# Two transformer blocks on one core: eight modulation tiles summed on VectorE, and the pattern count moved into the softmax's bias

**Profile.** How to read it: one execution, slowest core, us unless ns; L and a number is a source line. 1 busy time by engine, 2 the same in 40 slices (tenths; PEclk the granted TensorE clock), 3 DMA queues, 4 the chain that set the end, 5 groups by cost and what they waited for, 6 DMA issues and landing times.

```text
span 1593.5 us, 17862 instructions
## 1 busy us (share of the span) xinstructions
PE 1238.2 (78%) x7618; PEld 690.5 (43%) x7618; DVE 438.1 (27%) x918; ACT 229.5 (14%) x458; POOL 143.8 (9%) x143
## 2 busy tenths in 40 slices
PE   7999999999999999987666565566566666656556
PEld 4775579998888789842111111111111111111111
DVE  4636756775443477320000000000000000000001
ACT  2225522232103331120000000000000000000001
POOL 1100046650000031000000000000000000000000
PEclk9999999999999999999877877887887787888788
DMA  9886765457953334789999999999999999999997
GB/s 386 235 269 272 300 264 212 165 181 298 413 184 133 132 110 185 308 343 429 427 429 429 428 428 428 429 429 428 428 428 429 427 429 429 428 427 429 429 428 305
DMA packets 53414, 545.29 MB, mean 342 GB/s; under 512 B 5884, under 2 KB 7932, under 8 KB 14300
## 3 DMA queue, kind: packets, MB, share of 16 engines
q1 hardware_dynamic: 47724, 521.69, 80.8%
q0 software_dynamic: 3200, 18.43, 2.9%
q10 hardware_dynamic: 2416, 4.07, 0.7%
HBM read 539.97 MB, written 4.19 MB: 341 GB/s over the span
## 4 chain that ended last, share of the span: by engine, by line
PE 50%; DMA 41%; DVE 3%; another core or an unknown queue 3%; ACT 1%; issue 1%; SPq 1%; DVEq 0%; ACTq 0%
DMA arena<-in_exp_w_dram 18%; DMA tok<-in_exp_w_dram 12%; DMA ring<-in_exp_w_dram 9%; PE L L1945 8%; PE L L2110 7%; PE X L2329 6%; PE L L2057 5%; PE L L1787 4%; PE X L2357 3%; PE X L2004 3%; PE L L1798 2%; PE L L2229 2%; PE L L1930 2%; DMA ring<-in_w_ada_dram 2%; PE L L2370 1%
## 5 line engine op out<-in xcount | busy, mean ns | idle before, releaser
L2329 PE MATMUL X<-arena,side 128*32 128x512 f32 x1280 | 196.2, 744 | 120.5 <-DMA arena<-in_exp_w_dram 120.4
L2329 PEld LDWEIGHTS X<-arena,side 128*32 128x32 f32 x1280 | 39.9, 123 | 270.3 <-DMA arena<-in_exp_w_dram 195.5
L1621 DVE TENSOR_TENSOR side<-side,X 128x512 f32<-128x512 f32 x16 | 11.0, 688 | 498.0 <-ACT side L977 498.0
L2329 PE MATMUL X<-ring,side 128*32 128x512 f32 x512 | 85.3, 799 | 65.2 <-DMA ring<-in_exp_w_dram 65.2
L2357 PE MATMUL X<-ring,side 128*32 128x512 f32 x512 | 81.3, 767 | 49.2 <-DMA ring<-in_exp_w_dram 49.2
L2110 PE MATMUL L<-tok,ring 128*128 128x256 f32 x448 | 99.4, 379 | 0.3 <-ACT tok L813 0.3
L2110 PEld LDWEIGHTS L<-tok,ring 128*128 128x128 f32 x448 | 84.3, 190 | 13.9 <-issue 3.1
L641 POOL TENSOR_TENSOR side<-side 128x256 f32<-128x256 f32 x16 | 9.9, 616 | 870.4 <-DVE side L1631 807.6
L1626 DVE TENSOR_TENSOR side<-X,side 128x512 f32<-128x512 f32 x16 | 11.1, 692 | 281.3 <-PE X L2357 281.3
L977 ACT ACTIVATE side<-X 128x512 f32<-128x512 f32 x16 | 9.6, 597 | 514.5 <-PE X L2329 514.5
L2057 PE MATMUL L<-arena,ring 128*128 128x256 f32 x352 | 77.4, 379 | 0.3 <-DVE arena L1361 0.3
(11 more groups left out here) (402 smaller groups left out, 1656.2 us busy)
## 6 DMA issues: line engine op xcount, KB each, us to landing
arena<-in_exp_w_dram SPq DMA_DIRECT2D x96, 2048.0 KB, 50.1
ring<-in_exp_w_dram SPq DMA_DIRECT2D x64, 2048.0 KB, 50.1
ring<-in_w_in_dram SPq DMA_DIRECT2D x34, 1024.0 KB, 5.3
more<-in_exp_w_dram SPq DMA_DIRECT2D x15, 2048.0 KB, 49.8
tok<-in_exp_w_dram SPq DMA_DIRECT2D x15, 2048.0 KB, 49.2
ring<-in_w_ada_dram SPq DMA_DIRECT2D x24, 1024.0 KB, 9.0
ring<-in_w_up_dram SPq DMA_DIRECT2D x22, 1024.0 KB, 4.9
arena<-in_ada_w_dram POOLq DMA_DIRECT2D x15, 1024.0 KB, 10.1
```

The lines of the kernel that those rows point to most:

```text
L2329: last = MM(X[CAP * j:CAP * j + CAP, w, :], xe[:, k % 2, k // 2, :], v, start=(k == 0), stop=(k == KT - 1))
```

**Starting point.**

| what | value |
|---|---|
| time, median of three | 1596.66 us |
| profiled execution, its own time | 1595.29 us |
| its span | 1593.5 us |
| TensorE, VectorE, ScalarE, GpSimd busy, share of the span | 78%, 27%, 14%, 9% |
| TensorE busy, 100 to 130 us, 130 to 160, 160 to 190 | 29.71, 29.73, 27.80 us |
| VectorE busy in the same stretches | 5.61, 23.21, 20.41 us |
| ScalarE busy in the same stretches | 5.51, 20.16, 21.50 us |
| share of the transfer engines, same stretches | 0.75, 0.79, 0.96 |
| granted TensorE clock, same stretches | 1.00 each |
| ScalarE copy of turned probabilities, heads A | 576 ns each |

**Computes.**

```python
shift1, scale1, gate1, shift2, scale2, gate2 = split(silu(c) @ w_ada + b_ada, 6)   # six vectors of 1024
p = modulate(rms_norm(x, norm1_g), shift1, scale1) @ w_in
# heads A (8): three dilated windows, (128, 1), (512, 4), (2048, 16), mixed by their logsumexp;
#   together: weight of a key = count(patterns that hold it) * exp(score + bias), then normalised
# heads B (4): softmax(q1 k1 + bias) - lam * softmax(q2 k2 + bias), then subln
x = x + gate1 * (concat(a, b) @ w_out)
x = x + gate2 * ffn(modulate(rms_norm(x, norm2_g), shift2, scale2))
```

**Change tried.** The eight `w_ada` tiles of the second pair of vectors leave the ring. GpSimd loads them into free buffers during the first projection, VectorE multiplies each by its column of silu(c) and adds it up (`first_add`), and TensorE folds the sum over the partitions once (`mod_fold(1)`). The remaining eight units are multiplied in every second attention step. The constant input holds the logarithm of the count, with -1e30 where no pattern holds a key; it is added to the bias of heads A. The exponential of heads A then yields its sum itself, VectorE divides, and ScalarE's two scalings in a step of heads A go away.

```diff
-    u = [("ada", i) for i in range(8)] + [("win", i) for i in range(12)] + [("ada", i) for i in range(8, 24)]
+    u = [("ada", i) for i in range(8)] + [("win", i) for i in range(12)] + [("ada", i) for i in range(16, 24)]
...
+    logcnt = np.where(cnt > 0.5, np.log(np.maximum(cnt, 1.0)), -1e30)
...
+        first_wide = (more[:, 256:2304], at(8, 2048), at(78, 2048), more[:, 256:2304], at(20, 2048), at(32, 2048), more[:, 256:2304], at(40, 2048))
+        first_sum = hc.rearrange("p k t -> p (k t)")
...
             pool.wait_ge(S["slot7_landed"], 16)
-            load(hc[:, :, :], a["p_ctx"], "ctx_landed")
+            def first_load(j):
+                pool.dma_start(first_wide[j], a["w_ada"][0, j * P:j * P + P, 2048:4096]).then_inc(S[f"first{j % 4}_landed"], 16)
+            for j in range(3):
+                first_load(j)
...
+            again(pool, "first_summed", 1)
+            first_load(3)
+            reached(pool, "filt_ready")
+            first_load(4)
...
+            pool.wait_ge(S["HF_done"], 8)
+            pool.wait_ge(S["HN_done"], 2)
+            for j in (5, 6, 7):
+                again(pool, "first_summed", j - 2)
+                first_load(j)
+            pool.wait_ge(S["ada_folded"], 1)
+            load(hc[:, :, :], a["p_ctx"], "ctx_landed")
...
+                    again(act, "first_summed", 3)
                     act.dma_start(biasW[:, :, :], ...)
...
                     for i in range(2):
-                        if isb: ...
+                        A(sE[:, b, i, :], sS[:, b, i, :], ACT.Exp, bias=nmx[:, 2 * b + i:2 * b + i + 1],
+                          accum_out=zs[:, 2 * b + i:2 * b + i + 1]).then_inc(S["exp_ready"], 1)
-                if 1 <= p <= NP_:
+                if 9 <= p <= NP_:
...
-                    for i in range(2 if q < 8 else 1):
-                        last = A(sC[:, b, i, :], sC[:, b, i, :], ACT.Copy, scale=rz[:, 2 * b + i:2 * b + i + 1])
+                    A(sC[:, b, 0, :], sC[:, b, 0, :], ACT.Copy, scale=rz[:, 2 * b:2 * b + 1]).then_inc(S["probs_scaled"], 1)
...
             def unmask_bias():
-                link(V.tensor_scalar(at(62, T + P), cntW[:, :], 0.5, -1.0, ALU.is_lt, ALU.mult))
-                for h in range(NHA):
-                    last = V.scalar_tensor_tensor(biasW[:, h, :], at(62, T + P), 1e30, biasW[:, h, :], ALU.mult, ALU.add)
+                link(V.tensor_tensor(biasW[:, 0:NHA, :], biasW[:, 0:NHA, :], cntW.unsqueeze(1).broadcast_to([P, NHA, T + P]), ALU.add))
...
+            def first_add(j):
+                again(dve, f"first{j % 4}_landed", 16 * (j // 4 + 1))
+                if j:
+                    again(dve, "first_summed", j)
+                    done(V.scalar_tensor_tensor(first_sum, first_wide[j], csil[:, j:j + 1], first_sum, ALU.mult, ALU.add), "first_summed")
+                else:
+                    done(V.tensor_scalar(first_sum, first_wide[j], csil[:, j:j + 1], None, ALU.mult), "first_summed")
...
             head_inverse(0)
+            for j in range(3):
+                first_add(j)
             head_scales(0)
             filter_halves(0)
+            first_add(3)
             filter_halves(1)
+            for j in range(4, KT):
+                first_add(j)
             head_inverse(1)
             unmask_bias()
             head_scales(1)
...
+                link(V.reciprocal(rz[:, 2 * b:2 * b + 2], zs[:, 2 * b:2 * b + 2]))
...
                     for i in range(2):
-                        last = V.tensor_tensor_reduce(sC[:, b, i, :], sE[:, b, i, :], cntW[:, w0:w0 + T], 1.0, 0.0, ...)
+                        inv = V.tensor_scalar(sC[:, b, i, :], sE[:, b, i, :], rz[:, 2 * b + i:2 * b + i + 1], None, ALU.mult)
...
-            mod_products(8)
-            mod_products(9)
+            mod_fold(1)
+            mod_products(16)
             for p in range(17):
                 if p + 2 < 16:
                     scores(p + 2)
-                if p < 14:
-                    mod_products(10 + p)
+                if p < 14 and p % 2 == 0:
+                    mod_products(17 + p // 2)
                 if p < 16:
                     turn_probs(p)
-                if p == 8:
+                if p == 4:
                     mod_columns(1)
                 if p >= 1:
                     pv(p - 1)
```

More of the change, by code:

```diff
@@ L91 @@
          "up_top": ("qk_inv", 2), "up_right": ("max_ready", 16), "up_corner": ("qk_ready", 8),
-         "up_copied": ("qk_raw", 8), "ada2_landed": ("counts_landed", 16)}
+         "up_copied": ("qk_raw", 8), "ada2_landed": ("counts_landed", 16), "first0_landed": ("ctx_landed", 0), "first1_landed": ("router_landed", 0),
+         "first2_landed": ("masks_landed", 0), "first3_landed": ("dft_landed", 0), "first_summed": ("xT_done", 4)}
 CHAIN_OF = {step: chain for chain, steps in CHAINS.items() for step in steps}
 def units_of():
-    u = [("ada", i) for i in range(8)] + [("win", i) for i in range(12)] + [("ada", i) for i in range(8, 24)]
+    u = [("ada", i) for i in range(8)] + [("win", i) for i in range(12)] + [("ada", i) for i in range(16, 24)]
     u += [("wout", i) for i in range(4)] + [("ada2", m) for m in NORM2_FILL]
@@ L170, in constants @@
     sel = np.concatenate([sel, (np.arange(P)[:, None] % 32 == np.arange(NE + 1)[None, :]).astype(f)], axis=1)
-    return {"k_sel": sel, "k_sq0": sq0, "k_sq": sq.transpose(1, 0, 2), "k_oh": oh, "k_cnt": cnt.astype(f),
+    return {"k_sel": sel, "k_sq0": sq0, "k_sq": sq.transpose(1, 0, 2), "k_oh": oh, "k_logcnt": logcnt.astype(f),
             "k_dft": dft, "k_z": z.T, "k_win": win.reshape(P, TT, C)}
@@ L367, in mod_rows @@
                 return X[:, 1, :], HI[:, 1, 0, :]
-            return (L[:, 2, :], modrA) if g < 3 else (X[:, 1, :], modrB)
+            return (L[:, 4 - g, :], modrA) if g < 3 else (X[:, 1, :], modrB)
         csil = small[:, 0:8]
@@ L568, in _ @@
             pool.wait_ge(S["slot7_landed"], 16)
-            load(hc[:, :, :], a["p_ctx"], "ctx_landed")
+            def first_load(j):
+                pool.dma_start(first_wide[j], a["w_ada"][0, j * P:j * P + P, 2048:4096]).then_inc(S[f"first{j % 4}_landed"], 16)
+            for j in range(3):
+                first_load(j)
             load(dftE[:, :, :, :], a["k_dft"][:, 0:2, :, :], "dftE_landed")
-            load(cntW[:, :], a["k_cnt"], "counts_landed")
+            load(cntW[:, :], a["k_logcnt"], "counts_landed")
             reached(pool, "filt_abs")
@@ L678, in copy_mod_rows @@
             def copy_mod_rows(g):
-                if g == 4:
-                    act.wait_ge(S["ada_folded"], 1)
+                if g in (1, 4):
+                    act.wait_ge(S["ada_folded"], 1 if g == 1 else 2)
                 else:
@@ L723, in raw @@
                     return
+                if u == 4:
+                    again(act, "first_summed", 2)
                 A(qk[:, u, :, :].rearrange("p m t -> p (m t)"), L[:, j % 4, :], ACT.Copy).then_inc(S["qk_raw"], 1)
@@ L759, in context_squares @@
                 act.wait_ge(S["unit_done"], upos[("win", 11)] + 1)
-                act.wait_ge(S["ctx_landed"], 16)
+                act.wait_ge(S["ctx_landed"], 48)
                 sq = A(hn[:, 2 * i:2 * i + 2, :], hc[:, 2 * i:2 * i + 2, :], ACT.Square)
@@ L767, in _ @@
                 if p < NP_:
-                    isb, b = p >= 8, p % 2
+                    b = p % 2
                     act.wait_ge(S["max_ready"], p + 1)
@@ L782, in _ @@
                     act.wait_ge(S["inv_ready"], q + 1)
-                    for i in range(2 if q < 8 else 1):
-                        last = A(sC[:, b, i, :], sC[:, b, i, :], ACT.Copy, scale=rz[:, 2 * b + i:2 * b + i + 1])
-                    last.then_inc(S["probs_scaled"], 1)
+                    A(sC[:, b, 0, :], sC[:, b, 0, :], ACT.Copy, scale=rz[:, 2 * b:2 * b + 1]).then_inc(S["probs_scaled"], 1)
                 if p >= 2:
@@ L792, in _ @@
                     A(pT[:, q % 2, 0:n, :].rearrange("p a b -> p (a b)"), PTB[:, 0:n * P], ACT.Copy).then_inc(S["probs_copied"], 1)
-                if p in (6, 15):
-                    copy_mod_rows(1 if p == 6 else 2)
+                if p in (2, 15):
+                    copy_mod_rows(1 if p == 2 else 2)
                 if 10 <= p < 14:
@@ L1096, in unmask_bias @@
                 dve.wait_ge(S["counts_landed"], 16)
-                link(V.tensor_scalar(at(62, T + P), cntW[:, :], 0.5, -1.0, ALU.is_lt, ALU.mult))
-                for h in range(NHA):
-                    last = V.scalar_tensor_tensor(biasW[:, h, :], at(62, T + P), 1e30, biasW[:, h, :], ALU.mult, ALU.add)
-                link(last)
+                link(V.tensor_tensor(biasW[:, 0:NHA, :], biasW[:, 0:NHA, :], cntW.unsqueeze(1).broadcast_to([P, NHA, T + P]), ALU.add))
             def filter_halves(o):
@@ L1177, in pair_inverse @@
             def pair_inverse(p):
-                isb, b, t = p >= 8, p % 2, (p % 8) % 2
-                w0 = P * (1 - t)
+                isb, b = p >= 8, p % 2
                 dve.wait_ge(S["exp_ready"], 2 * p + 2)
```

(30 more changed lines are left out.)

**Outcome.** Run time went up by 0.71%.

The kernel after takes 1607.42 us (median of six, 1606.54 to 1609.91), the kernel before beside it 1596.06 us: a ratio of 1.0071, 95% interval 1.0061 to 1.0082. It is 11.4 us slower; the forecast was 1593.2 us.

A forecast was written before the change was run, and what follows sets the result against it. TensorE was taken to bound the attention steps at 2.80 us, with gains passing whole through the closing expert-weight stream. The sum was 1596.7 - 4.3 (attention) + 0.8 (late tiles) = 1593.2 us, between 1589.0 and 1597.3.

The forecast's parts named there:

- about 0.8 us for the late tiles: Before attention: the last sum, loaded beside the bias, may hold the second head norm by a microsecond or so; 0.8 us added.
- 4.3 us of gain in attention: Attention: fourteen steps at about 2.5 instead of 2.75 us save 3.5 us; a softmax starting without scaling saves about 0.8.
- 17.92 us of idle time: VectorE before attention: idle time expected to hold most of the sums after the first three, at most 2.7 us each.
- The strongest way to a slower kernel: Before attention: late loads share engines with ring and bias, last sum 7 us late, scores held; 1600 us; slower 0.11.
- the softmax's loop: Attention steps: without a product TensorE has 1.81 us of work, so scores, maximum, exponentials and copy hold steps near 2.5 us.
- the old gap of 7.41 us: VectorE before attention: idle time in the kernel before, expected to hold the first three sums, at most 2.7 us each.
- A shift of attention's end: After attention: a gain moves the start of the closing expert-weight stream and passes through whole to the kernel's end.

**Why the prediction was wrong.**

**The main cause.** The kernel became 11.4 us slower since five of the eight tiles that moved to GpSimd's loads, numbers 3 to 7, arrive late: VectorE waited 9.1, 0.2, 9.9, 3.2 and 3.2 us for them. They land just where the bias load and the ring (the eight slots through which the other weights stream) want the same transfer engines. In VectorE's program the sums of these tiles stand ahead of the second norm of queries and keys (the second head norm), which attention waits for. With the bytes of the five tiles cut to 64 columns each and all waits and sums kept, the kernel took 1595.30 us, 1.2 us under the kernel before and within the uncertainty; with only the last three cut, 1598.61 us. So the last three tiles cost 9.2 us and tiles 3 and 4 another 3.3 us. No run left the tiles whole and moved their sums behind the head norm.

**The step that failed: about 0.8 us for the late tiles.** The prediction's sum was 4.3 us of gain in attention less 0.8 us for late tiles. It saw that the last three tiles are loaded after the filter spectra and beside the bias, and let the last sum hold the second head norm by a microsecond or so. Measured, the term is 12.5 us (9.2 + 3.3). The head norm began at 136.63 us for 126.93, 9.7 us late. The term was mis-sized because the tiles' landing was never estimated: VectorE's 17.92 us of idle time was set against at most 2.7 us a sum, and what fills that time are waits of 9.9, 3.2 and 3.2 us for the transfers. Three loads of 1 MB issued from 112.3 to 113.9 us took 11.0, 15.9 and 20.5 us to land. The stretch's spare transfer time could have been read before: from 100 to 130 us the engines were already 75% busy.

**What the tiles do to the bias load was not in the sum at all.** The bias landed 33.2 us after its issue, for 14.5 before, and VectorE waited 4.3 us for it after the sums and the head norm were done. With one head of bias in place of twelve the kernel took 1603.00 us: 6.5 us of the loss stayed, and 4.8 went. That split is rough, since the tiles too landed about 3 us earlier beside the smaller bias load. The Trainium skill, page "DMA: Bandwidth & Descriptors", section "Issuing engines are not separate DMA queues", says that transfers begun by ScalarE, SyncE or GpSimd run on the same 16 engines and interleave. The traces agree: the bias is ScalarE's transfer, the tiles are GpSimd's, and the bias took 33.2 us with three whole tiles beside it and 23.4 us with 64 columns of each.

**Tile 3 was overlooked.** Its buffer comes free only after the first sum, it took 20.3 us to land, and VectorE's sum of it stands ahead of the second half of the filter spectra, for which TensorE waited 2.7 us. After this wait the granted clock was 0.50 from 110 to 112 us, the level of 1.2 GHz; in the kernel before it was at 2.4 GHz throughout. It was back at 1.00 from 114 us on. The 3.3 us fit the wait and the clock together, but no run takes the two apart, nor tile 3 from tile 4.

**The strongest way to a slower kernel was the right one, and too small.** That rival, set beside the forecast, named the late loads, the shared engines and the held head norm, at 1600 us for sums that end 7 us late. Measured were sums 9.7 us late, a bias behind them, and 1607.42 us. It stood at a chance of 0.11.

**The gain of 4.3 us in attention did not come either.** TensorE lost seven of the fourteen products of 0.99 us in the steps, and the attention stage, with the five tiles cut, still took 45.8 us for 46.0, of which about 1 us is a lower clock at its end; in the kernel after it took 44.65 us. The prediction put the new bound into the softmax's loop, near 2.5 us in each of fourteen steps. That could not hold in the seven steps that keep a product, where TensorE alone has 2.80 us of work: one took 2.81 us. The step without a product took 2.66 us, and for another reason: TensorE's value product waits for VectorE's copy of an older one out of PSUM, and that copy stood behind the next maxima, about 0.75 us too late. With the copy ahead of the maxima one such step took 1.82 us, attention 41.8 us, and the kernel (five tiles cut) 1591.79 us, 3.9 us under the kernel before. Part of the rest is the softmax: TensorE then waits 4.2 us for ScalarE's copies.

**What was right.** The sums themselves: 1.19 us for the first, 2.35 us for the others, the first three inside the old gap of 7.41 us with 1.40 us to spare. By the prediction's own bound, 3 x 2.7 = 8.1 us, they would not have fitted, so a part of this was luck. The joined logarithm costs nothing: alone on the kernel before it took 1595.47 us, 1.0 us less and within the uncertainty. A shift of attention's end does go through to the end of the kernel: 11.2 us at the output projection, 11.4 us in the time.

**What to carry to other kernels.**

Idle time of an engine is room for its own work, not for the loads that feed it: size the landing of each moved load from rows of the stretch where it will run, with every other load there (here 11 to 25 us for 1 MB, with the transfer engines 75% busy before anything was added), and see what stands behind it in program order. When work is taken from the engine that bounds a loop, ask which wait it was hiding: a short copy queued behind a longer instruction of the same engine can give most of the gain back (here attention took 45.8 us with it and 41.8 us without), and changing their order is cheap.

**What the runs showed of the hardware that was not expected.**

A transfer's landing depended on its neighbours at least as much as on its size. The bias load of 2304 KB landed after 14.5, 14.9, 21.2, 23.4 and 33.2 us in five kernels, and a twelfth of it, 192 KB, still took 10.2 us beside three whole tiles. The load of tile 3 took 20.3 us with 1024 KB and 15.4 us with 32 KB. That the bias took 21.2 us even where five tiles were cut to 64 columns goes with a ring that ran late: its first load behind `w_in` was issued at 82.74 us for 77.88, and in the first 14.5 us beside the bias it moved 3.5 MB for 2.2 in the kernel before. Tiles 0 to 2, loaded whole ahead of it, may be why; no run cuts those.

A sum over 128x2048 float32 that multiplies by a column and adds a second tensor took 2.35 us on VectorE, the plain multiplication by a column 1.19 us, half of it.
